# z times sigmoid in the scan, from ACT's exponential and VectorE's reciprocal in place of ACT's silu

**Profile.** One profiled execution on the slowest core, in us unless ns is written; L12 is line 12 of the kernel. 1 busy time (PEld: TensorE's weight loads), 2 busy tenths in 40 slices (PEclk: granted clock), 3 DMA queues, 4 the chain that ended last, 5 costly groups with the idle time before them and its releaser, 6 DMA issues.

```text
span 842.3 us, 11761 instructions
## 1 busy us (share of the span) xinstructions
PE 750.9 (89%) x4746; PEld 576.0 (68%) x4746; DVE 425.3 (50%) x734; ACT 341.8 (41%) x517; POOL 100.9 (12%) x118
## 2 busy tenths in 40 slices
PE   3999889899986877859999999899998999898997
PEld 2888668656542433439998888567886887676785
DVE  4665654611111101167778555475659655555563
ACT  4654652110000000045656555624456454846351
POOL 0224000000000000010000564520000404000000
PEclk9999999999999988979999999979999999998799
DMA  9968519799999999972545223204654555211101
GB/s 347 378 206 299 200 70 423 306 374 421 403 420 421 421 419 421 393 276 101 199 164 193 96 101 101 73 27 169 226 167 140 198 189 165 96 51 51 41 10 51
DMA packets 59782, 185.48 MB, mean 220 GB/s; under 512 B 4688, under 2 KB 5456, under 8 KB 48336
## 3 DMA queue, kind: packets, MB, share of 16 engines
q1 hardware_dynamic: 59296, 183.62, 57.7%
q10 hardware_dynamic: 432, 1.10, 0.4%
HBM read 183.66 MB, written 1.05 MB: 219 GB/s over the span
## 4 chain that ended last, share of the span: by engine, by line
PE 70%; DMA 11%; DVE 9%; ACT 5%; issue 2%; POOL 2%; SPq 1%; ACTq 0%; DVEq 0%; POOLq 0%
PE bank L1610 11%; PE bank L1612 11%; PE bank L1611 11%; PE bank L1790 4%; DMA x_residual<-in_w_down 3%; DMA ring<-in_w_gate 3%; DMA arena<-in_w_down 3%; PE bank L1885 3%; PE bank L1886 3%; PE bank L1887 3%; PE bank L1764 3%; PE bank L1832 2%; PE bank L1801 2%; PE bank L2054 2%; DVE ring_r L1076 2%
## 5 line engine op out<-in xcount | busy, mean ns | idle before, releaser
L1076 DVE TENSOR_TENSOR ring_r<-ring,ring_r 128x2048 fp32r<-128x2048 f32 x72 | 165.0, 2310 | 47.9 <-ACT ring_r L639 47.8
L1610 PE MATMUL bank<-ring_r 128*128 128x512 f32 x352 | 140.6, 399 | 19.2 <-DVE ring_r L1076 14.4
L639 ACT ACTIVATE ring_r<-ring 128x2048 fp32r<-128x2048 f32 x72 | 136.8, 1914 | 37.0 <-PE bank L1612 32.8
L1612 PE MATMUL bank<-ring_r,hT_r 128*128 128x512 f32 x352 | 138.3, 393 | 0.0
L1611 PE MATMUL bank<-ring_r 128*128 128x512 f32 x352 | 138.0, 392 | 0.0
L1610 PEld LDWEIGHTS bank<-ring_r 128*128 128x128 f32 x352 | 66.8, 190 | 33.5 <-DVE ring_r L1076 14.4
L1612 PEld LDWEIGHTS bank<-ring_r,hT_r 128*128 128x128 f32 x352 | 66.7, 189 | 14.4
L1611 PEld LDWEIGHTS bank<-ring_r 128*128 128x128 f32 x352 | 66.9, 190 | 13.3
L1790 PE MATMUL bank<-ring,arena 128*32 128x256 f32 x640 | 65.2, 396 | 8.9 <-DMA ring<-in_w_gate 8.9
L1338 DVE TENSOR_TENSOR wr<-bank,wr 128x256 f32<-128x256 f32 x8 | 3.4, 425 | 131.0 <-ACT wr L762 131.0
L1790 PE MATMUL bank<-arena 128*32 128x256 f32 x384 | 53.5, 426 | 7.7 <-DMA arena<-in_w_gate 7.7
(11 more groups left out here) (280 smaller groups left out, 1339.4 us busy)
## 6 DMA issues: line engine op xcount, KB each, us to landing
ring<-in_w_up SPq DMA_DIRECT2D x28, 1024.0 KB, 24.1
arena<-in_w_gate SPq DMA_DIRECT2D x20, 1024.0 KB, 21.5
ring<-in_m_in SPq DMA_DIRECT2D x20, 1024.0 KB, 7.4
arena<-in_w_down SPq DMA_DIRECT2D x16, 1024.0 KB, 22.9
ring<-in_w_in SPq DMA_DIRECT2D x12, 1024.0 KB, 12.4
ring<-in_w_gate SPq DMA_DIRECT2D x12, 1024.0 KB, 15.4
ring<-in_m_out SPq DMA_DIRECT2D x8, 1024.0 KB, 5.1
ring<-in_ple_gate SPq DMA_DIRECT2D x8, 1024.0 KB, 5.1
```

The costliest lines, as they stand in the source:

```text
L639: act.activation(w_hi(h, of), ring[:, of.slot(of.split[h]), :], ACT.Copy).then_inc(w_hi_ready, 1)
L1076: dve.tensor_tensor(ring_r[:, slot, :], ring[:, slot, :], w_hi(h, of).bitcast(F32), ALU.subtract)\
L1610: pe.matmul(banks[bank0 + t][:, :], a, wh[:, k, :], start=kt == 0, stop=False)
L1612: ins = pe.matmul(banks[bank0 + t][:, :], b, wh[:, k, :], start=False, stop=kt == n_kt - 1)
```

**Starting point.**

- median of three runs: 845.46 us
- the profiled execution: its time, its span: 844.07 us, 842.3 us
- busy share of TensorE, VectorE, ACT, GpSimd: 89%, 50%, 41%, 12%
- mean granted clock of TensorE, as a share of full speed: 0.956
- granted clock from 501 to 506 us, and from 549.5 to 555 us: 1.00 and 0.50
- chain that ended last: TensorE, DMA, VectorE, ACT: 70%, 11%, 9%, 5%
- VectorE tensor_tensor, bank and SBUF, 128x512 (the sum of y): 692 ns

**Reference program.**

```python
def mamba2_mixer(h, norm_g, w_in, conv_w, conv_b, dt_bias, A_log, d_skip, y_g, w_out):
    bsz, s, _ = h.shape
    u = rmsnorm(h, norm_g)
    zxbcdt = u @ w_in
    z = zxbcdt[..., :D_INNER]
    ...
    y = ssd_chunked_scan(xs, dt, A, Bm, Cm)
    y = y + d_skip.astype(y.dtype)[:, None] * xs
    y = y.reshape(bsz, s, D_INNER) * jax.nn.silu(z)
    y = rms(y.reshape(bsz, s, N_GROUPS, D_INNER // N_GROUPS)).reshape(bsz, s, D_INNER) * y_g
    return y @ w_out
```

**Modification.** Block 0 of z keeps Silu. For blocks 1 to 3 ACT computes exp(-z) from the bank into SBUF and adds one in place, each 128x512, two tiles to a block. VectorE takes the reciprocal in place, multiplies it with z from the bank and signals `z_ready`. ACT does its part after its copy of x and ahead of the exponentials of the decays of step 2, 4 or 6; before, the silu came after these and after the copy of the state. VectorE does its part after the exponents of the step and ahead of the sum of y and the weight split.

```diff
-            def z_silu(c):
+            def z_silu():
+
+                act.wait_ge(used_b, AT_Z + 2)
+                for t in range(TT):
+                    act.activation(z[:, t, 0:512], banks[t][:, :], ACT.Silu).then_inc(z_ready, 1)
+
+            def z_exp(c):
 
                 act.wait_ge(used_b, AT_Z + 2 * c + 2)
                 for t in range(TT):
-                    act.activation(z[:, t, 512 * c:512 * c + 512], banks[(6 if c else 0) + t][:, :], ACT.Silu)\
-                       .then_inc(z_ready, 1)
+                    v = z[:, t, 512 * c:512 * c + 512]
+                    link(act.activation(v, banks[6 + t][:, :], ACT.Exp, scale=-1.0))
+                    act.activation(v, v, ACT.Identity, bias=1.0).then_inc(zexp_ready, 1)
...
                 act.wait_ge(xT_ps, k + 1)
                 act.activation(ym[:, c, 512 * g:512 * g + 512], banks[k % 2][:, :], ACT.Copy)\
                    .then_inc(xt_ready, 1)
+                if k in (2, 4, 6):
+                    z_exp(k // 2)
                 for b in range(2):
                     act.wait_ge(seg_ready, 2 * k + b + 1)
                     v = seg[:, k % 2, 512 * b:512 * b + 512]
                     act.activation(v, v, ACT.Exp).then_inc(dec_ready, 1)
                 if 1 <= k <= 4:
                     state_copy(k - 1)
-                if k in (2, 4, 6):
-                    z_silu(k // 2)
                 if k <= 6:
                     hi(17 + k)
...
+            def z_gate(c):
+
+                for t in range(TT):
+                    v = z[:, t, 512 * c:512 * c + 512]
+                    dve.wait_ge(zexp_ready, 2 * c + t - 1)
+                    link(dve.reciprocal(v, v))
+                    dve.tensor_tensor(v, banks[6 + t][:, :], v, ALU.mult).then_inc(z_ready, 1)
+
             for k in range(8):
...
                     ins.then_inc(seg_ready, 1)
+                if k in (2, 4, 6):
+                    z_gate(k // 2)
                 if k >= 1:
                     y_out(k - 1)
                     lo(16 + k)
```

More of the change, by code:

```diff
@@ L350, in two_blocks @@
             "dt_ps", "dt_dve", "dt_act", "dtA_ready", "cum_ps"))
+        zexp_ready = sem("zexp_ready")
         acum_ready, decay_ready, conv_done, xc_ready, z_ready = map(sem, (
@@ L815, in _ @@
             hi(16)
-            z_silu(0)
+            z_silu()
             act.wait_ge(acum_ready, 1)
```

**Forecast.** The prediction took TensorE to bound the scan, with z's gate delaying it: 3.9 us at each of two waits and 6.9 us at the third, together 14.7 us, plus 5 us for the clock; 864.5 us predicted, range 857 to 871 us.

**Outcome.** New time over old: 1.0163, so slower.

The changed kernel takes 859.62 us (median; 859.3 to 860.3 us), the kernel before 845.21 us in the same comparison: 14.4 us more, a ratio of 1.0163 with a 95% interval of 1.0131 to 1.0196. The profiled execution took 859.61 us, with a span of 857.8 us.

What follows compares the result with a forecast made beforehand.

Steps and rivals of the forecast that it cites:

- What bounds the scan: TensorE sets the scan's pace; taking six table loads off ACT wins at most 0.85 us at each of the first two waits.
- The length of the reciprocal: On VectorE in the gate of z: 6.3 ns a column, so about 3.4 us for each 128x512 reciprocal, two per block.
- The two waits ahead of the products, 3.9 us each: At TensorE's first two waits, z is free 9.5 us after its product ends, formerly 5.7 us: 3.9 us more each.
- The third block, 6.9 us: At the third wait, VectorE's sum of y, weight split and next decays begin 9.5 us after the product, formerly 2.6 us.
- The clock, 5 us more: TensorE idles some 4.8 us before two products, which then run slower: 2.5 us added for each, 5 us in all.
- nothing behind the scan gives time back: After the scan, none of the time added by the longer waits and slower products is recovered.
- The way out to the other side: Reciprocal at other VectorE operations' rate, 0.7 us a tile: two 0.85 us waits go, about 844 us; faster by over 0.3%: 0.04.

**Why the prediction was right, and where a step of it was not.**

It said 864.5 us, 857 to 871 us; 859.62 us was measured, 14.4 us more than the 845.21 us of the kernel before in the same comparison. The terms of its sum are 14.7 us and 5 us, 19.7 us in all, which on the median of 845.46 us makes 865.2 us and not 864.5 us.

The main cause is the reciprocal on VectorE. For the first two of the three changed blocks of z it stands between the end of one z product and the start of the next, and for the third ahead of VectorE's sum of y, for which TensorE's later work waits. It takes 3347 ns for 128x512, six times, on the path. With a plain product of 0.43 us in its place and all else of the change kept, the kernel took 843.81 us, against 844.66 us before; with the reciprocal of half the columns, 1.75 us each, it took 849.11 us.

- **What bounds the scan.** The prediction held that TensorE idles only 0.85 us at the first two waits, so that taking six table loads off ACT can win at most that. Right, but for a small size: a wait that goes is worth 1.1 us. With the silu merely moved ahead of the decays, all six loads kept (7.7 us of ACT), both waits were gone and TensorE reached the second half of step 5 2.2 us earlier; with the whole change but no reciprocal, and so no loads, it was the same 2.2 us. The two kernels took 843.40 and 843.81 us. The Trainium skill, ScalarE: Activation LUTs, What ACT_TABLE_LOAD costs, puts each switch of tables at 1.28 us for the load and 1.38 us for a drain. The load's 1283 ns agree with this trace. The drain doesn't show in it: the load at 488.30 us starts 0.01 us after ACT's copy of the state, and the silu 0.02 us after the load, so 1.3 us is the price here.
- **The length of the reciprocal.** Worked out at 3.4 us from 553 ns for 64 columns and 163 ns for 2; measured 3.35 us. This step carried the forecast. The two lengths now measured, 1.75 us for 256 and 3.35 us for 512 columns, give 6.25 ns a column. The Trainium skill, VectorE: DVE Perf Modes, First, the fixed hardware budget, says that the reciprocal is an iterative divide with a repeat count of 8. The trace agrees in so far as the reciprocal took 4.8 times as long as z's product of the same size, 3.35 against 0.69 us.
- **The two waits ahead of the products, 3.9 us each.** Measured 3.8 us each: TensorE idled 4.62 us and not 0.85 us. The prediction's own pieces, 8.2 us on VectorE and 1.2 us on ACT less the 5.7 us of before, give 3.7 us.
- **The third block, 6.9 us.** The prediction had VectorE's sum of y, its weight split and the next decays wait for the last z block's reciprocals. Measured 6.7 us: from the second half of step 5 to the second half of the embedding product of step 6 it took 17.67 us (538.85 to 556.52 us), before 11.00 us. In the trace the sum of y begins right behind the last product with z. That it need not stand there is argued from the order on VectorE; no run put it first.
- **The clock, 5 us more.** The prediction took 2.5 us for each product behind a long wait; its rows, 2.05 against 1.02 us for one pair of matmuls, don't give that figure. This term was mis-sized, and so was the sentence that nothing behind the scan gives time back. Each product behind 4.62 us of idle time took 7.20 us and not 5.58 us, 1.6 us more, not 2.5 us: the granted clock was 0.76 over the whole product, so it rose again within it. And about 3.0 us came back at the end of the scan: the second half of the embedding product took 3.70 us at the full clock, before 5.19 us at a granted clock of 0.70, and the matmuls behind it saved the rest. Net, the clock cost 0.2 us, not 5 us. That is 4.8 us of the 5.3 us by which the terms together were too high. The range was wide enough for this miss; the step itself was wrong.

The terms as measured, from the scan to the end of the mixer, are 2 x 3.8 + 6.7 + 2 x 1.6 - 3.0 = 14.5 us. That the low clock of the two products is real shows in the kernel with the whole change in which TensorE filled these two waits with matmuls that nobody reads: the products took 5.58 us again and the kernel 855.25 us. The Trainium skill, TensorE: Matmul & The Clock Gate, Part 1, names the two levels, 1.2 GHz when TensorE has been idle and 2.4 GHz when it has been busy; the fall behind a 4.62 us wait agrees with that. What decides after a shorter wait stays open: behind the same 2.58 us the second half of the embedding product took 5.19 us in the kernel before and 3.70 us with the change on blocks 1 and 2 alone. The fast one was seen in all four kernels where a reciprocal of the full width made TensorE wait 4.6 us earlier in the scan, and not in the three others measured and the kernel before. But those three had longer waits of 3.92 to 4.83 us right ahead of it, so the pair just named alone compares like with like, with one trace for each kernel, and no run shows why.

The way out to the other side, a reciprocal at the rate of other VectorE operations, was priced at 844 us: two waits of 0.85 us gone and nothing else. With an operation of 0.43 us in its place the kernel took 843.81 us. The number fits partly by luck: the two waits gave 2.2 us, but at the third block the new order cost 2.25 us, so that the stretch from the scan to the end of the mixer was as long as before (0.1 us more), and the 0.85 us between the medians is within the noise.

**What to carry to other kernels.**

Before trading one table switch of ACT (1.28 us here) for work on another engine, look at what the consumer waits for: here it idled 0.85 us, and the replacement put 8.1 us of VectorE into the same place. A reciprocal over a wide tile is no ordinary VectorE operation, 3.35 us on 128x512 against 0.69 us for a product, and two short ones in the profile were enough to price it. And price lost TensorE clock from the rows as a net term: what falls in one place may not fall in the next.

**What the runs showed of the hardware.**

- The reciprocal of fp32 on VectorE is linear in columns: 163 ns for 2, 553 ns for 64, 1.75 us for 256, 3.35 us for 512.
- A wait of 1.42 us on TensorE left the next product at the full clock (5.57 us at 1.00); one of 4.62 us cost it 1.6 us. Waits of 2.2 to 2.7 us went either way, 3.70 or 5.19 us for the same eight matmuls; behind 3.9 to 4.8 us these took 5.20 to 6.24 us.
- Costs tied to the clock don't add: up to the end of the mixer the change in two blocks cost 7.8 us, in the third 3.8 us, and in all three 14.5 us. Each of the three got about 3.0 us back from the clock behind the scan.
- Two VectorE operations took longer at one place, with the reciprocal replaced: 1.19 and 3.13 us, where they took 0.69 and 2.29 us in the kernel before.
